# Four staging places for the memory products, and earlier loads of tables and x for the first joint

## The edit

The staging places for the products go from two (both in the tile pf) to four, of which the new ones lie in xs and zz, tiles that the convolution uses later; the waits are moved to the store of four products before, and the first readers and writers of pf, xs and zz wait for the last four stores. The loads of the cos and sin tables for the first half go from 16 to 60 slots ahead of the first joint, that of the gain gM from 14 to 50. Of the next job's x, the first pair is loaded 54 slots ahead (36 before) and the second 37 (24 before), with their squares and the first pair's scaling earlier too; the third pair's squares are moved by one slot or none.

```diff
@@ -189,7 +189,7 @@
 }
 
 JOINT = (
-    ((-36, -28, -27, -25, -18, -17), (-24, -19, -18, -17, -16, -15), (-16, -13, -12, -11, -10, -9), (-11, -8, -7, -6, -5, -4)),
+    ((-54, -42, -41, -38, -18, -17), (-37, -27, -26, -17, -16, -15), (-16, -12, -12, -11, -10, -9), (-11, -8, -7, -6, -5, -4)),
     ((-34, -26, -25, -23, -16, -15), (-22, -17, -16, -14, -13, -12), (-13, -10, -9, -8, -7, -6), (-7, -2, -1, 1, 2, 3)),
     ((-34, -26, -25, -23, -16, -15), (-22, -17, -16, -14, -13, -12), (-13, -8, -9, -9, -7, -6), (-7, -2, -3, 1, 2, 3)),
     ((-34, -26, -25, -23, -15, -15), (-22, -17, -16, -14, -13, -12), (-13, -10, -9, -9, -7, -6), (-7, -2, -1, 1, 2, 3)),
@@ -326,8 +326,8 @@
                 put(end + sq1, "newton", nk)
 
     b1 = base[1]
-    put(b1 - 16, "cs", 0)
-    put(b1 - 14, "gM", (0, "mix"))
+    put(b1 - 60, "cs", 0)
+    put(b1 - 50, "gM", (0, "mix"))
     for i in range(2):
         put(b1 - 6, "sq", ("N1", 0, 0), i)
         put(b1 - 4, "xn", ("N1", 0, 0), i)
@@ -506,8 +506,9 @@
     t1 = at("t1", [128, 512], F32, t_addr)
     t2 = at("t2", [128, 512], F32, t_addr + 2048)
     gM = at("gM", [128, D], F32, t_addr)
-    xs = sb("xs", [128, 512], F32)
-    zz = sb("zz", [128, 514], F32)
+    xs_addr, zz_addr = room(2048), room(2080)
+    xs = at("xs", [128, 512], F32, xs_addr)
+    zz = at("zz", [128, 514], F32, zz_addr)
     zprev = sb("zprev", [128, 4, 2], F32)
     zh = sb("zh", [128, 2], F32)
     sq_addr = room(4096)
@@ -523,7 +524,7 @@
     pT_addr = room(4096)
     pT = [at(f"pT{i}", [128, 2, 512], BF16, pT_addr + 2048 * i) for i in range(2)]
     vx = at("vx", [128, KC, MEM], BF16, pT_addr)
-    stage = [at(f"stage{i}", [128, D], BF16, pf_addr + 2048 * i) for i in range(2)]
+    stage = [at(f"stage{i}", [128, D], BF16, a) for i, a in enumerate((pf_addr, pf_addr + 2048, xs_addr, zz_addr))]
     gcol = sb("gcol", [128, GCOLS], F32)
     cbf = sb("cbf", [128, 3, 128], BF16)
     ones = sb("ones", [128, 1], BF16)
@@ -581,7 +582,7 @@
     s_pos = sig("pos_landed", 16)
     s_tab = [sig(f"table_stored{i}", 16) for i in range(2)]
     s_kept = [[sig(f"{n}_tile_kept{i}", 16) for i in range(8)] for n in ("ffn", "mix")]
-    s_prod = [sig(f"product_stored{i}", 16) for i in range(2)]
+    s_prod = [sig(f"product_stored{i}", 16) for i in range(4)]
     pe_full = sig("pe_bank_full")
     act_gate = sig("act_tanh_done")
     act_norm = sig("act_square_done")
@@ -602,6 +603,7 @@
 
 
 
+    products_stored = [("prodst", c) for c in range(12, 16)]
     B = Banks()
     POOLS = {"f": (0, 1, 2), "s": (4, 3), "x": (6, 5), "y": (5, 6, 7), "w": (3, 4, 5, 6, 7)}
     turn = {n: 0 for n in POOLS}
@@ -1109,7 +1111,7 @@
 
             k = ("a", H, gi)
             i, f = r_soft.take(k), r_pf.take(k)
-            for s in seen.need(("max", k), ("prodst", 14), ("prodst", 15), ("pfread", r_pf.prev(k)) if r_pf.prev(k) is not None else None):
+            for s in seen.need(("max", k), *products_stored, ("pfread", r_pf.prev(k)) if r_pf.prev(k) is not None else None):
                 e.wait_ge(*s)
             for n in range(4):
                 half, h2 = n // 2, n % 2
@@ -1157,16 +1159,16 @@
                 elif kind == "KQ":
                     h, p = a
                     key, c = ("KQ", h, p), 2 * h + p // 2
-                    for s in seen.need(("bank", key), ("prodst", c - 2)):
-                        e.wait_ge(*s)
-                    e.activation(out=stage[c % 2][:, (p % 2) * 512:(p % 2) * 512 + 512], in_=ps[:, B.of(key), :], func=AF.Copy,
+                    for s in seen.need(("bank", key), ("prodst", c - 4)):
+                        e.wait_ge(*s)
+                    e.activation(out=stage[c % 4][:, (p % 2) * 512:(p % 2) * 512 + 512], in_=ps[:, B.of(key), :], func=AF.Copy,
                                  scale=1.0 / 16).then_inc(*act_out.tick(("free", key), ("staged", c)))
                 elif kind == "VO":
                     h, mb, n = a
                     key, c = ("VO", h, mb, n), 8 + 2 * h + mb
-                    for s in seen.need(("prodst", c - 2)):
-                        e.wait_ge(*s)
-                    evict(key, stage[c % 2][:, n * 512:n * 512 + 512], ps[:, B.of(key), :], ("staged", c))
+                    for s in seen.need(("prodst", c - 4)):
+                        e.wait_ge(*s)
+                    evict(key, stage[c % 4][:, n * 512:n * 512 + 512], ps[:, B.of(key), :], ("staged", c))
                 elif kind == "sin":
                     i, w = a
                     for s in seen.need(("ang", i, w)):
@@ -1192,7 +1194,7 @@
                     e.copy(out=zh[:, 0:2], in_=ps[:, B.of(("zhalo", H, c)), 2:4]).then_inc(*act_out.tick(("zh", c)))
                 elif kind == "xc":
                     H, c = a
-                    for s in seen.need(("bank", ("xc", H, c)), ("xsread", H, c - 1) if c else ("xsread", H - 1, 3)):
+                    for s in seen.need(("bank", ("xc", H, c)), *products_stored, ("xsread", H, c - 1) if c else ("xsread", H - 1, 3)):
                         e.wait_ge(*s)
                     e.copy(out=xs[:, :], in_=ps[:, B.of(("xc", H, c)), :]).then_inc(
                         *act_out.tick(("free", ("xc", H, c)), ("xs", H, c)))
@@ -1320,7 +1322,7 @@
         def conv_z(H, c):
             gk = ("gc", H, c)
             before = (H, c - 1) if c else (H - 1, 3)
-            for s in seen.need(("bank", gk), ("xs", H, c), ("zprev", H, c), ("ztaps", *before)):
+            for s in seen.need(("bank", gk), ("xs", H, c), *products_stored, ("zprev", H, c), ("ztaps", *before)):
                 e.wait_ge(*s)
             e.tensor_copy(out=zz[:, 0:2], in_=zprev[:, c, :]).then_inc(*dve_conv.tick(("zhead", H, c)))
             e.tensor_tensor(out=zz[:, 2:514], in0=ps[:, B.of(gk), :], in1=xs[:, :], op=ALU.mult).then_inc(
@@ -1612,8 +1614,8 @@
         def load(key, landed, under):
             for s in seen.need(*[("tileread", k) for k in under], *[("kept", k) for k in under if is_kept(k)],
                                ("kept", kept(key)) if kept(key) is not None and kept(key) != key else None,
-                               *([("prodst", 7), ("prodst", 6)] if key[1] == "kq" else []),
-                               *([("prodst", 15), ("prodst", 14)] if key[1] == "vo" else [])):
+                               *([("prodst", c) for c in range(4, 8)] if key[1] == "kq" else []),
+                               *(products_stored if key[1] == "vo" else [])):
                 e.wait_ge(*s)
             t = views[key]
             e.dma_start(out=t[:, :, :], in_=tile_src(key).rearrange("p (k n) -> p k n", n=t.shape[2])).then_inc(
@@ -1788,16 +1790,16 @@
                     c = 2 * h + hp
                     for s in seen.need(("staged", c)):
                         e.wait_ge(*s)
-                    e.dma_start(out=kq_d.ap()[h * 128:(h + 1) * 128, hp * 1024:(hp + 1) * 1024], in_=stage[c % 2][:, :]).then_inc(
-                        *s_prod[c % 2].tick(("prodst", c)))
+                    e.dma_start(out=kq_d.ap()[h * 128:(h + 1) * 128, hp * 1024:(hp + 1) * 1024], in_=stage[c % 4][:, :]).then_inc(
+                        *s_prod[c % 4].tick(("prodst", c)))
                 elif kind == "vost":
                     h, mb = a
                     c = 8 + 2 * h + mb
                     for s in seen.need(("staged", c)):
                         e.wait_ge(*s)
                     e.dma_start(out=vo_d.ap().rearrange("(q p) (k n) -> p q k n", q=4, k=KC)[:, :, 2 * h + mb, :],
-                                in_=stage[c % 2][:, :].rearrange("p (q n) -> p q n", q=4)).then_inc(
-                        *s_prod[c % 2].tick(("prodst", c)))
+                                in_=stage[c % 4][:, :].rearrange("p (q n) -> p q n", q=4)).then_inc(
+                        *s_prod[c % 4].tick(("prodst", c)))
                 elif kind == "tstore":
                     i, w = a
                     for s in seen.need(("tab", i, w)):
```

## The program it belongs to

```python
def reference(x, mem, positions, g_ffn1, w_ffn1_in, w_ffn1_out, g_mix, w_mix_in, sinks, conv_w,
              g_attn_out, g_conv_out, w_mix_out, g_mem, g_xattn, w_xq, w_xkv, w_xo,
              g_ffn2, w_ffn2_in, w_ffn2_out, g_final):
    h = x
    h = h + 0.5 * swiglu(rms_norm(h, g_ffn1[l]), w_ffn1_in[l], w_ffn1_out[l])
    proj = rms_norm(h, g_mix[l]) @ w_mix_in[l]          # q, k, v, gate_b, gate_c, xc
    q, k = rope(q, positions), rope(k, positions)       # cos and sin of positions * inv_freq
    attn = sliding_window_attention(q, k, v, sinks[l])  # window 128
    conv = gate_b * causal_depthwise_conv3(gate_c * xc)
    h = h + concat(rms_norm(attn, g_attn_out[l]), rms_norm(conv, g_conv_out[l])) @ w_mix_out[l]
    h = h + memory_cross_attention(rms_norm(h, g_xattn[l]), rms_norm(mem, g_mem[l]), w_xq[l], w_xkv[l], w_xo[l])
    h = h + 0.5 * swiglu(rms_norm(h, g_ffn2[l]), w_ffn2_in[l], w_ffn2_out[l])
    return rms_norm(h, g_final)

def memory_cross_attention(u, mem_n, w_xq, w_xkv, w_xo):
    q = (u @ w_xq).reshape(b, s, X_HEADS, X_HEAD_DIM)
    k, v = jnp.split(mem_n @ w_xkv, 2, axis=-1)
    scores = jnp.einsum('bshd,bmhd->bhsm', q, k) * (X_HEAD_DIM ** -0.5)
    o = jnp.einsum('bhsm,bmhd->bshd', jax.nn.softmax(scores, axis=-1), v)
    return o @ w_xo
```

## Where the time went without the edit

| | us |
|---|---|
| median of 3 executions | 2704.0 (2695.9 to 2704.1) |
| the profiled execution | 2709.3 |
| its span on the slowest core (core 5) | 2707.7 |
| spans of the 8 cores | 2681.0 to 2707.7 |
| core 4, the next slowest | 2706.1 |
| granted TensorE clock, cores 0 to 7 | 0.991 to 0.998 |

### One profiled run, no edit

The page is one execution under the profiler, slowest core; times in us unless marked ns, Lnnn a source line. Parts: engine busy times, 40 slices in busy tenths (PEclk is TensorE's granted clock), DMA queues, the critical chain, the costliest instruction groups (busy, mean ns, idle before and its releaser), DMA issues.

```text
span 2707.7 us, 45777 instructions; the slowest of 8 cores (2681.0 to 2707.7 us)
## 1 busy us (share of the span) xinstructions
PE 2648.5 (98%) x15326; PEld 1362.0 (50%) x15326; DVE 1554.4 (57%) x2942; ACT 875.2 (32%) x1996; POOL 367.0 (14%) x693
## 2 busy tenths in 40 slices
PE   6999999999999999999999999999999999999998
PEld 3544444554455445544554455446544654464443
DVE  4543557546754775466548655675476656655334
ACT  3212433233432343222434232433233432343111
POOL 2100111111111111101111111111111110101001
PEclk9999999999999999999999999999999999999999
DMA  9788999453555248877664435445534472424422
GB/s 198 124 192 183 211 244 265 122 181 113 175 180 174 90 125 220 209 188 180 181 208 162 139 133 174 165 125 160 179 92 147 149 254 84 132 83 147 148 83 90
DMA packets 127011, 434.00 MB, mean 160 GB/s; under 512 B 15040, under 2 KB 20800, under 8 KB 126784
## 3 DMA queue, kind: packets, MB, share of 16 engines
q0 software_dynamic: 64960, 235.14, 34.5%
q1 hardware_dynamic: 61824, 195.93, 21.8%
HBM read 389.69 MB, written 97.12 MB: 180 GB/s over the span
## 4 chain that ended last, share of the span: by engine, by line
PE 93%; DMA 2%; DVE 2%; issue 1%; ACT 1%; POOL 0%; DVEq 0%; SPq 0%; POOLq 0%; ACTq 0%
PE ps L719 88%; PE ps L762 2%; DMA xst<-x 1%; DMA vo<-stage 1%; PE ps L877 1%; DMA hF<-x 1%; PE ps L914 1%; DVE xn L1256 1%; PE ps L891 1%; PE ps L903 1%; PE ps L805 0%; ACT pfour L1117 0%; DVE hF L1265 0%; ACT uF L1068 0%; PE ps L926 0%
## 5 line engine op out<-in xcount | busy, mean ns | idle before, releaser
L719 PE MATMUL ps<-uF,wt 128*128 128x512 bf16 x5632 | 1295.2, 382 | 6.1 <-DVE sg L1228 5.2
L719 PEld LDWEIGHTS ps<-uF,wt 128*128 128x128 bf16 x5632 | 546.1, 98 | 645.1 <-issue 56.5
L719 PE MATMUL ps<-wt,act 128*128 128x512 bf16 x2816 | 635.1, 380 | 0.5 <-DVE sg L1228 0.5
L1034 ACT ACTIVATE sg<-ps 128x512 f32<-128x512 f32 (+1 forms) x374 | 216.6, 579 | 845.4 <-PE ps L719 774.9
L719 PEld LDWEIGHTS ps<-wt,act 128*128 128x128 bf16 x2816 | 272.7, 98 | 318.4 <-issue 9.7
L1228 DVE SCALAR_TENSOR_TENSOR sg<-sg,ps 128x512 f32<-128x512 f32 (+1 forms) x374 | 247.0, 660 | 234.9 <-ACT sg L1034 233.6
L1243 DVE SCALAR_TENSOR_TENSOR hF<-ps,hF 128x512 f32<-128x512 f32 x256 | 176.8, 691 | 310.9 <-PE ps L719 289.1
L1236 DVE TENSOR_TENSOR act<-sg,ps 128x512 bf16<-128x512 f32 x352 | 242.2, 688 | 127.8 <-PE ps L719 99.8
L719 PE MATMUL ps<-uM,wt 128*128 128x512 bf16 x1088 | 258.4, 380 | 2.8 <-ACT xs L1197 1.0
L719 PE MATMUL ps<-wt,mixT 128*128 128x256 bf16 (+1 forms) x1536 | 242.1, 308 | 3.7 <-ACT uF L1068 3.7
L719 PEld LDWEIGHTS ps<-wt,mixT 128*128 128x128 bf16 x1536 | 148.0, 98 | 77.8 <-issue 8.3
(11 more groups left out here) (174 smaller groups left out, 2039.9 us busy)
## 6 DMA issues: line engine op xcount, KB each, us to landing
wt<-k_in POOLq DMA_DIRECT2D x121, 512.0 KB, 5.8
wt<-w_ffn_in POOLq DMA_DIRECT2D x55, 512.0 KB, 11.7
wt<-k_out POOLq DMA_DIRECT2D x48, 512.0 KB, 4.7
k_in<-wt SPq DMA_DIRECT2D x44, 512.0 KB, 12.8
hF<-x SPq DMA_DIRECT2D x32, 512.0 KB, 7.0
h<-hF SPq DMA_DIRECT2D x32, 512.0 KB, 8.2
hM<-h SPq DMA_DIRECT2D x32, 512.0 KB, 6.6
wt<-kq POOLq DMA_DIRECT2D x32, 512.0 KB, 5.4
```

Source lines behind the costliest of these rows:

```text
L719: m = e.matmul(out, lhsT=a, rhs=b, start=i == 0, stop=i == len(pairs) - 1)
L1034: e.activation(out=t[:, 0:n], in_=ps[:, B.of(unit), 0:n], func=AF.Tanh, scale=0.5).then_inc(*act_gate.tick(("sg", unit)))
```

## On the chip

About level: a run takes 0.26% less time than it did.

| | before | after |
|---|---|---|
| median of 20 executions | 2697.34 us | 2692.35 us |
| lowest | 2695.63 us | 2683.37 us |
| ratio after to before, 95% interval | | 0.9974 [0.9961, 0.9986] |
| spans of the 8 cores in the profiled execution | 2681.0 to 2707.7 us | 2677.6 to 2697.9 us |
| slowest core of that execution | core 5 | core 3 |

The kernel is 0.26% faster by the ratio, about 7 us (the medians of the table differ by 5.0 us); the sign is clear. It was forecast 7 us faster, 2697 us from a time before of 2704.0 us, which was the median of 3 executions; over 20 executions the time before is 2697.34 us.

A forecast was written before the change was run, and what follows sets the result against it. TensorE, busy for 98% of the span, was taken to bound the kernel. Savings of 4.55 + 2.50 + 0.6 + 0.27 made about 8 us, one given back for core 4: 2697 us, range 2688 to 2706.

The forecast's parts named there:

- The main cause: At 232.89 on core 5: TensorE idled 4.55 us behind a slow vo store; four staging places save the 4.55 us.
- The table loads: At 309.13: moving sixteen table loads and gM from behind the x load lands it 3.1 us earlier, covering 2.50 us.
- The early x pairs: At 277.90: TensorE idled 0.27 us; loading the early x pairs sooner saves that at most.
- The rest of 1.90 us near 324 us: At 323.96: last x load starts some 3.1 us earlier, TensorE is 2.50 us ahead; about 0.6 of 1.90 us goes.
- The strongest counter-case: Near 210 us: tables and x enter 94% busy DMA engines, weight tiles land late, TensorE idles 9.7 us; about 2709 us.

## Looking back

### Why the prediction came out right in size, and where its steps failed

**The main cause, right.** The forecast of 7 us rested first on the wait for a staging place: the results of eight small matrix products (vo) are put into staging places and stored from there, and TensorE idled 3.4 to 4.6 us near 231 us on seven of eight cores, because a store took about 19 us and the next product but one needed its place. With four staging places and nothing else changed the kernel took 0.9975 [0.9964, 0.9986] of the time before, the whole change 0.9974 [0.9961, 0.9986]. That wait went to zero on all cores. The store itself is no faster (20.4 us on core 5 after); only its time to be done was doubled. This is the main cause of the measured gain: alone it shortened the mean span of a core by 5.8 us, of 9.4 us for the whole change. Alone, the earlier loads of x (the next job's input, loaded in pairs of blocks) shortened it by 4.7 us, so the two overlap; a kernel with two staging places and everything else changed was not run.

**Its size, too small.** The 4.55 us of idle time were priced as 4.55 us. TensorE ran at a granted clock of 0.57 for the 4 us behind the wait, and 16 matmuls took 5.30 us instead of 3.62 us, so the wait cost about 6.2 us. The same is seen behind a wait of 6.20 us with the table loads put back, where 11 matmuls took 3.96 us instead of 2.54 us. Per core the change took away 4.9 us of idle time and 2.4 us of this. The Trainium skill, page "TensorE: Matmul & The Clock Gate", section "HAM oscillation — how this bites in real kernels", describes this effect, waits for DMA that send TensorE back to half clock; the trace agrees for these waits, while behind the wait of 3.39 us on core 0 the same 16 matmuls took 3.61 us, at full clock. It was there to be read before: the two numbers, 5.30 and 3.62 us, stood in the same timeline.

**The table loads, wrong.** A joint is the seam between two jobs, where four pairs of blocks of the next job's x are loaded, scaled and transposed. The step was that sixteen table loads issued directly behind the third x pair's load made it take 12.75 us, and that moving them would end the wait of 2.50 us near 309 us on core 5 (near 305 us over all cores). Moving tables and gM alone made the kernel 0.20% slower (1.0020 [1.0003, 1.0037]): the load got 0.7 to 1.0 us faster from it, not 3.1 us, and the wait near 305 us fell only from 2.91 to 1.91 us a core. And the first vo store, now behind the sixteen table loads in SyncE's queue, was issued 3.1 to 9.0 us later on every core, so the wait near 231 us grew from 3.41 to 4.76 us a core, though the slowest vo store landed in 12.3 to 16.5 us instead of 14.6 to 19.4. In the whole change the tables' move shows no gain: without it the mean span of a core is 2682.8 us, with it 2682.5 us (two sets of executions), and TensorE's waits are even 0.55 us a core shorter without it. The step took the loads behind the slow load for its cause because they were its neighbours in the queue.

**The early x pairs, underrated.** The earlier loads of the first two pairs were priced at 0.27 us at most, for a wait of their own; the third pair keeps its slot. Yet with four staging places its load landed 2.3 us sooner with them early, and the wait near 305 us fell from 2.68 us a core (staging places and tables, no x pairs) to 0.48 us; the mean span fell from 2685.5 to 2682.5 us (two sets of executions). With the x pairs alone moved, the wait fell from 3.41 to 1.68 us on the four cores where it can be read, and the mean span from 2691.9 to 2687.2 us. The step failed by looking at the moved loads' own waits only. What lies between is argued and in part open: before, SyncE's queue waited 7.5 us for a tile and held back 1.4 MB of weight stores until 10 us ahead of the third pair's load; with the whole change these stores left 18 us ahead of it. But with the x pairs alone they left as early, and the load gained only 1.3 us.

**The rest of 1.90 us near 324 us, wrong in kind.** It was taken as a fixed wait of which 0.6 us would go. It is a wait of single cores: two cores had it before (4.10 and 1.90 us) and two with the whole change (2.99 and 5.02 us). The sum of such waits did not fall, 0.75 us a core before and 1.00 us after. The fourth pair's load starts only when the third is scaled, so two slow loads in a row put a core behind. Given tiles of its own, the fourth pair made no core wait there.

**The strongest counter-case came true in small.** The forecast named early tables and x entering full DMA engines as the way to a slower kernel. Weight stores (k_in) took 13 to 17 us to land (median of each core) between 205 and 255 us on the eight cores, against 5 to 10 us before; GpSimd stood 10 us behind one of them, VectorE behind GpSimd, and four of eight cores got a new wait of 1.6 to 2.8 us near 252 us, 0.97 us a core. It is absent with the table loads put back, where k_in took 8 to 13 us. It is also absent with the x pairs put back, though k_in took 12.5 to 15.4 us there and GpSimd waited 11 to 14 us for it on four of eight cores: VectorE then scales the first pair only at 267 to 268 us. So it takes both, a late root (the factor by which VectorE scales x) with the early tables and a scaling slot early enough to meet it.

**The size of 7 us, in part luck.** The errors cancel. The forecast counted too little for the first wait (no clock) and for the x pairs, gave the tables a gain that they do not have, took 0.6 us from the wait near 324 us, which did not get shorter, and put nothing at the new wait of 0.97 us a core. It also added up the waits of core 5 alone, 9.2 us, of which all went in the profiled execution, while the slowest core was then another one. And the time of 2697 us that it named was, over 20 executions, the time before the change (2697.34 us); the time after is 2692.35 us.

**Why the measured gain is not larger.** The metric is the slowest core. Staging places alone bring the mean span of a core from 2691.9 to 2686.1 us, the x pairs and tables bring it on to 2682.5 us, but the slowest core stays (2689.8 and 2690.4 us): with the whole change 7 of 18 executions have the slowest core at 2694.7 to 2697.9 us and 10 have it below 2687 us (one has 2709.4 us). In the one traced execution the core that ends late is one hit by long waits at joints: it had 5.02 us at 321 us and 4.21 us at 2189 us, at a later joint that the change does not touch. How much of the tail comes from the first joint was not settled: the run that ended the wait at the first joint's fourth pair had 3 of 72 core spans above 2692 us instead of 12 of 144, too few to tell.

### What to carry to other kernels

Price an idle stretch of TensorE by the wait plus the slow matmuls behind it: look at the granted clock and at the time of the first matmuls after the gap. Before blaming a load's slowness on what was issued behind it, look at what is in flight ahead of it, and at what its queue holds back while it waits for a buffer. Before moving loads to an earlier place in a queue, look at what will stand behind them there: here it was the one store that TensorE waited for. Read such waits on every core: one that all cores share moves the mean, one that hits single cores moves the slowest, and the metric may see only the second.

### What was not expected of the hardware

- A wait of 4.55 us was followed by a stretch at a granted clock of 0.57 over 4 us; the loss of 1.7 us is a third of the wait again. It did not follow every wait: on core 0 the 16 matmuls behind a wait of 3.39 us took 3.61 us, at a granted clock of 1.00, and on core 5 the granted clock stayed at 1.00 behind the wait of 1.90 us.
- With the whole change, the time to land of one form of load, 512 KB from x at the same place in the program, ranged from 8.5 us to 12.2 us (the slower of a pair) over the eight cores of one execution, and the cores with the longest loads had the longest waits: 12.2 and 11.6 us on the two cores that waited more than 1 us near 302 us.
- Sixteen small loads ahead of a store in one queue delayed its issue by 3.1 to 9.0 us (5.9 us in the mean of the cores). The slowest store landed 3.7 us faster in the mean (14.6 against 18.2 us), which did not make up for it.
- A kernel in which 98% of the span is TensorE's still lost 0.3% to a few waits of 2 to 5 us in one joint's neighbourhood, none of which shows in the page's tenths.
